# Weight rows in the order of the reference: short runs for gate and up, four quarter buffers for down

### What does this kernel compute?

```
x  = x + concat(conv_out, pool_out) @ w_out          # w_out 2048 x 2048
h  = rmsnorm(x, g_ffn)
glog = h @ w_rg + b_rg ; elog = h @ w_re + b_re      # 4 groups, 32 experts
group = argmax(glog); two best experts of the group, weights softmax(top2) * softmax(glog)[group]
for e in range(32):                                  # D_MODEL 2048, D_EXPERT 512
    a = silu(h @ w_gate[e]) * (h @ w_up[e])          # w_gate[e], w_up[e]: 2048 x 512
    y = y + gates[:, e:e+1] * (a @ w_down[e])        # w_down[e]: 512 x 2048
x = x + y
y_prompt, y_sample = rmsnorm(x, g_final)
```

### What was edited?

Gate and up are viewed as `"e (k p) f -> p e k f"`: partition p holds the channels p, 128 + p, 256 + p and so on. The four k-steps of a chunk are then four runs of 2 KiB in DRAM, 256 KiB apart, and in SBUF `wgu` is laid out k, then gate or up, then column. Down is viewed as `"e (q p) d"`: four transfers of 1 MiB with runs of 8 KiB, each into a buffer of its own with a semaphore of its own. TensorE waits for each quarter, and SyncE waits to refill each quarter only for that quarter's last use. All permuted views, the second gain `gfp` with its transfer, its semaphore and VectorE's wait for it are gone; `pgf`, which the router's weights already use, takes its place. Numbers and shapes of matmuls stay.

```diff
@@ -126,7 +126,6 @@
         pvT = sb("pvT", [P, 64])
-        gfp = sb("gfp", [P, KT])
@@ -214,16 +213,15 @@
         strow = words(arena, O_HT, 2 * DC, AK).rearrange("p (a c) -> p a c", a=2)
-        wgu = words(arena, 0, GU_WORDS).rearrange("p (c g k f) -> p c g k f", c=4, g=2, k=4)
...
-        wdn = [[words(arena, GU_WORDS + 2 * h * D, 2 * D) for h in range(2)],
-               [words(xT, 0, 2 * D), words(stage, 2 * D, 2 * D)]]
...
-        wgu_first = words(stage, D, D).rearrange("p (g k f) -> p g k f", g=2, k=2)
+        wgu = words(arena, 0, GU_WORDS).rearrange("p (k g f) -> p k g f", k=KT, g=2)
...
+        wdn = [[words(arena, GU_WORDS + q * D, D) for q in range(4)],
+               [words(xT, 0, D), words(xT, D, D), words(stage, 2 * D, D), words(stage, 3 * D, D)]]
...
+        wgu_first = words(stage, D, D).rearrange("p (k g f) -> p k g f", k=2, g=2)
...
         xTk = xT[:, :].rearrange("p (k t) -> p k t", k=KT)
-        x1p = x1r[:, :, :].rearrange("r t (k p) -> r t p k", k=KT)
@@ -241,7 +239,6 @@
         pv_in = sem("pv_in")
-        gfp_in = sem("gfp_in")
@@ -250,7 +247,7 @@
         gu_in = [sem(f"gu_in{c}") for c in range(4)]
-        wd_in = [[sem(f"wd_in{s}{h}") for h in range(2)] for s in range(2)]
+        wd_in = [[sem(f"wd_in{s}{q}") for q in range(4)] for s in range(2)]
@@ -342,9 +339,9 @@
         wpool = w_pool[0].rearrange("g (a p) d -> p (g a) d", p=P)
-        wgate = w_gate[0].rearrange("e (p k) f -> p e k f", p=P)
-        wup = w_up[0].rearrange("e (p k) f -> p e k f", p=P)
-        wdown = w_down[0].rearrange("e (h p j) d -> p e h j d", h=2, j=2)
+        wgate = w_gate[0].rearrange("e (k p) f -> p e k f", p=P)
+        wup = w_up[0].rearrange("e (k p) f -> p e k f", p=P)
+        wdown = w_down[0].rearrange("e (q p) d -> p e q d", p=P)
@@ -376,21 +373,17 @@
                 for g, src in ((0, wgate), (1, wup)):
-                    w = src[:, bass.DynSlice(e, 1), k:4 * c + 4, :].rearrange("p o k f -> p (o k f)")
-                    sp.dma_start(wgu[:, c, g, k - 4 * c:4, :].rearrange("p k f -> p (k f)"), w).then_inc(gu_in[c], 16)
+                    w = src[:, bass.DynSlice(e, 1), k:4 * c + 4, :].rearrange("p o k f -> p (o k) f")
+                    sp.dma_start(wgu[:, k:4 * c + 4, g, :], w).then_inc(gu_in[c], 16)
...
                 for g, src in ((0, wgate), (1, wup)):
-                    w = src[:, bass.DynSlice(e, 1), 0:2, :].rearrange("p o k f -> p (o k f)")
-                    sp.dma_start(wgu_first[:, g, :, :].rearrange("p k f -> p (k f)"), w).then_inc(first_in, 16)
...
-            def load_wd_part(e, s, h, j):
-                w = wdown[:, bass.DynSlice(e, 1), h, j, :].rearrange("p o d -> p (o d)")
-                sp.dma_start(wdn[s][h][:, j * D:(j + 1) * D], w).then_inc(wd_in[s][h], 16)
...
-            def load_wd(e, s, h):
-                w = wdown[:, bass.DynSlice(e, 1), h, :, :].rearrange("p o j d -> p (o j d)")
-                sp.dma_start(wdn[s][h], w).then_inc(wd_in[s][h], 16)
+                    w = src[:, bass.DynSlice(e, 1), 0:2, :].rearrange("p o k f -> p (o k) f")
+                    sp.dma_start(wgu_first[:, :, g, :], w).then_inc(first_in, 16)
...
+            def load_wd(e, s, q):
+                w = wdown[:, bass.DynSlice(e, 1), q, :].rearrange("p o d -> p (o d)")
+                sp.dma_start(wdn[s][q], w).then_inc(wd_in[s][q], 16)
@@ -408,20 +401,20 @@
                     sp.wait_ge(mix_ready, CT)
-                    load_wd_part(0, 0, 1, 1)
+                    load_wd(0, 0, 3)
...
                         sp.wait_ge(x1_ready[a], CT // 2)
-                    load_wd_part(1, 1, 0, 0)
+                    load_wd(1, 1, 0)
             sp.wait_ge(o_mm, KT - 2)
-            load_wd_part(1, 1, 1, 0)
-            load_wd_part(1, 1, 1, 1)
+            load_wd(1, 1, 2)
+            load_wd(1, 1, 3)
...
             load_first(1)
-            for h, j in ((0, 0), (0, 1), (1, 0)):
-                load_wd_part(0, 0, h, j)
+            for q in range(3):
+                load_wd(0, 0, q)
...
                 sp.wait_ge(x1_ready[a], CT)
-            load_wd_part(1, 1, 0, 1)
+            load_wd(1, 1, 1)
@@ -434,9 +427,9 @@
             def down(e, n, s):
-                for h in range(2):
-                    sp.wait_ge(wd_used, 4 * n + 2 * h - 6)
-                    load_wd(e, s, h)
+                for q in range(4):
+                    sp.wait_ge(wd_used, 4 * n + q - 7)
+                    load_wd(e, s, q)
@@ -683,10 +676,9 @@
                         for k in range(4 * c, 4 * c + 4):
-                            w = wgu_first[:, :, k, :] if s == 1 and k < 2 else wgu[:, c, :, k - 4 * c, :]
...
                                 last = pe.matmul(ps[4 + s][BLK * h:BLK * (h + 1), :], xgT[:, k, BLK * s:BLK * (s + 1)],
-                                                 w[:, :, 256 * h:256 * (h + 1)], start=(k == 0), stop=(k == KT - 1))
+                                                 (wgu_first if s == 1 and k < 2 else wgu)[:, k, :, 256 * h:256 * (h + 1)], start=(k == 0), stop=(k == KT - 1))
@@ -700,13 +692,12 @@
                         half, j = q // 2, q % 2
-                        if j == 0:
-                            pe.wait_ge(wd_in[s][half], 16 * i + 32)
+                        pe.wait_ge(wd_in[s][q], 16 * i + 16)
...
                                                  aT[:, j * P + BLK * half:j * P + BLK * (half + 1)],
-                                                 wdn[s][half][:, j * D + 1024 * h + 512 * m:j * D + 1024 * h + 512 * (m + 1)],
+                                                 wdn[s][q][:, 1024 * h + 512 * m:1024 * h + 512 * (m + 1)],
@@ -954,8 +945,7 @@
                     dve.wait_ge(act_chain, TT * o + t + 1)
-                    dve.tensor_copy(x1p[:, t, bass.DynSlice(32 * o, 32), :],
-                                    ps[2 + t][0:TR, :].rearrange("r (p k) -> r p k", k=KT)).then_inc(row_evac, 1)
+                    dve.tensor_copy(x1r[:, t, bass.DynSlice(512 * o, 512)], ps[2 + t][0:TR, :]).then_inc(row_evac, 1)
@@ -1028,10 +1018,9 @@
                 dve.tensor_tensor(xgT[:, 4 * b:4 * b + 4, :], ps[SELB[b]][:, :].rearrange("p (k s) -> p k s", k=4),
-                                  gfp[:, 4 * b:4 * b + 4, None].to_broadcast([P, 4, P]), ALU.mult).then_inc(xgT_ready, 1)
...
...
-            dve.wait_ge(gfp_in, 16)
+                                  pgf[:, 4 * b:4 * b + 4, None].to_broadcast([P, 4, P]), ALU.mult).then_inc(xgT_ready, 1)
...
@@ -1129,8 +1118,7 @@
                     dve.wait_ge(sl_ready, n + 1)
-                    dve.tensor_tensor(a_sb[:, :].rearrange("p (j f) -> p f j", j=2), sl_sb[:, :].rearrange("p (f j) -> p f j", j=2),
-                                      ps[4 + s][:, 256:512].rearrange("p (f j) -> p f j", j=2), ALU.mult).then_inc(a_ready, 1)
+                    dve.tensor_tensor(a_sb[:, :], sl_sb[:, :], ps[4 + s][:, 256:512], ALU.mult).then_inc(a_ready, 1)
@@ -1157,8 +1145,7 @@
                 dve.wait_ge(yg_in[2 * t], 16)
-                a3 = a.rearrange("r (p k) -> r p k", k=KT)
-                link(dve.scalar_tensor_tensor(out=a3, in0=a3, scalar=wt[:, 0, t:t + 1], in1=x1p[:, t, :, :], op0=ALU.mult, op1=ALU.add))
+                link(dve.scalar_tensor_tensor(out=a, in0=a, scalar=wt[:, 0, t:t + 1], in1=x1r[:, t, 0:D], op0=ALU.mult, op1=ALU.add))
@@ -1188,7 +1175,6 @@
             pool.dma_start(bias[:, NG:NR], b_re[0:1, :].to_broadcast([TR, NE])).then_inc(bias_in, 16)
-            pool.dma_start(gfp[:, :], g_ffn[0].rearrange("(p k) -> p k", p=P)).then_inc(gfp_in, 16)
```

### What did one profiled run look like?

How to read it: one execution, slowest core, us unless ns; L and a number is a source line. 1 busy time by engine, 2 the same in 40 slices (tenths; PEclk the granted TensorE clock), 3 DMA queues, 4 the chain that set the end, 5 groups by cost and what they waited for, 6 DMA issues and landing times.

```text
span 1413.8 us, 16591 instructions
## 1 busy us (share of the span) xinstructions
PE 1252.3 (89%) x6463; PEld 711.5 (50%) x6463; DVE 347.0 (25%) x685; ACT 130.1 (9%) x245; POOL 118.1 (8%) x166
## 2 busy tenths in 40 slices
PE   7999989999999999888998898998898998898850
PEld 6777767777874544344443344433344343344210
DVE  5099972111151210101101011010101101011117
ACT  3011013000010000000000000000000000000003
POOL 3022135000000000000000000000000000000004
PEclk7999999999999999999999999999999999999985
DMA  9244332566359999999999999999999999999964
GB/s 247 89 162 134 119 119 77 204 238 237 119 194 362 423 423 424 423 423 421 423 422 423 425 422 422 421 423 424 422 423 422 424 422 422 421 422 421 374 202 125
DMA packets 100772, 464.58 MB, mean 329 GB/s; under 512 B 10079, under 2 KB 52191, under 8 KB 62099
## 3 DMA queue, kind: packets, MB, share of 16 engines
q1 hardware_dynamic: 95200, 455.93, 80.9%
q0 software_dynamic: 5392, 7.86, 1.8%
q10 hardware_dynamic: 155, 0.45, 0.1%
HBM read 456.67 MB, written 20.80 MB: 338 GB/s over the span
## 4 chain that ended last, share of the span: by engine, by line
DMA 51%; PE 34%; issue 7%; DVE 6%; SPq 1%; ACT 0%; ACTq 0%; DVEq 0%; POOLq 0%
DMA arena<-in_w_up_dram 48%; PE bank L544 13%; PE bank L688 13%; PE bank L707 3%; DVE arena L918 3%; PE bank L667 2%; DMA stage<-in_w_in_dram 2%; DVE arena L1161 1%; SPq L380 1%; PE bank L602 1%; DVE tn L865 0%; PE bank L619 0%; PE bank L572 0%; DMA arena<-expert_rows 0%; PE bank L616 0%
## 5 line engine op out<-in xcount | busy, mean ns | idle before, releaser
L688 PE MATMUL bank<-arena,stage 128*64 128x512 f32 x1920 | 429.6, 595 | 74.1 <-DMA arena<-in_w_up_dram 74.1
L544 PE MATMUL bank<-arena,stage 128*128 128x288 f32 x1280 | 317.6, 410 | 2.3 <-DMA stage<-in_w_in_dram 2.3
L688 PEld LDWEIGHTS bank<-arena,stage 128*64 128x64 f32 x1920 | 139.3, 137 | 356.8 <-issue 293.3
L544 PEld LDWEIGHTS bank<-arena,stage 128*128 128x128 f32 x1280 | 243.7, 191 | 69.2 <-DMA stage<-in_w_in_dram 2.7
L667 PEld LDWEIGHTS bank<-x1w,x1r 96*128 96x128 f32 x1536 | 174.0, 192 | 26.0 <-issue 26.0
L667 PE MATMUL bank<-x1w,x1r 96*128 96x128 f32 x1536 | 180.2, 277 | 0.0
L1132 DVE TENSOR_TENSOR a_sb<-sl_sb,bank 128x256 f32<-128x256 f32 x32 | 19.4, 605 | 504.7 <-ACT sl_sb L817 504.7
L707 PE MATMUL bank<-arena,aT 128*64 128x512 f32 x512 | 113.4, 595 | 8.5 <-ACT aT L819 8.5
L1273 POOL DMA_INDIRECT expert_rows<-ysb,cur_d x32 | 31.3, 978 | 882.1 <-DVE ysb L1141 880.7
L918 DVE SCALAR_TENSOR_TENSOR arena<-arena,wdw 128x256 f32<-128x256 f32 x240 | 103.0, 502 | 0.0
L1141 DVE COPY ysb<-bank 128x512 f32<-128x512 f32 x32 | 22.1, 691 | 261.4 <-PE bank L707 261.4
(11 more groups left out here) (214 smaller groups left out, 522.6 us busy)
## 6 DMA issues: line engine op xcount, KB each, us to landing
arena<-in_w_gate_dram SPq DMA_DIRECT2D x112, 1024.0 KB, 16.8
arena<-in_w_up_dram SPq DMA_DIRECT2D x112, 1024.0 KB, 25.7
arena<-in_w_down_dram SPq DMA_DIRECT2D x30, 2048.0 KB, 21.7
xT<-in_w_down_dram SPq DMA_DIRECT2D x15, 2048.0 KB, 24.1
stage<-in_w_down_dram SPq DMA_DIRECT2D x15, 2048.0 KB, 25.5
stage<-in_w_in_dram SPq DMA_DIRECT2D x12, 2048.0 KB, 8.0
stage<-in_w_out_dram SPq DMA_DIRECT2D x8, 2048.0 KB, 8.1
stage<-in_w_gate_dram SPq DMA_DIRECT2D x16, 512.0 KB, 18.9
```

What stands on the lines that cost most here:

```text
L544: last = pe.matmul(ps[bank][:, 0:NTOK], wsl[a][:, k, cc * P:(cc + 1) * P], rhs[:, k, :], start=(n == 0), stop=(n == KT - 1))
L688: last = pe.matmul(ps[4 + s][BLK * h:BLK * (h + 1), :], xgT[:, k, BLK * s:BLK * (s + 1)], w[:, :, 256 * h:256 * (h + 1)], start=(k == 0), ...
```

### What were the times without the change?

| | |
|---|---|
| median of 3 runs | 1416.38 us (1415.66 to 1418.11) |
| the profiled execution | 1415.66 us |
| its span, first to last instruction | 1413.8 us |
| TensorE busy in the span | 1252.3 us, 89% |
| moved by the DMA engines | 464.58 MB, mean 329 GB/s |

### What was expected?

The DMA engines were taken to bound the kernel until expert 30's last chunk. Packets +53.7, idle gaps -3.1, row copies -1.0, `a_sb` -0.4 and last sum -4.1 gave +45.1 us: 1461.5, range 1438 to 1490.

### Faster or slower?

The edit cost 3.2% of the run time.

The changed kernel is slower: 1459.93 us median (1458.68 to 1462.64, 4 runs) against 1416.19 us (4 runs beside it), a ratio of 1.0316 with a 95% interval of 1.0299 to 1.0334, +43.7 us. The forecast was 1461.5.

The account below looks back on a forecast made before the run.

Parts of the forecast that it names:

- What bounds the kernel: Expert stage up to expert 30's last chunk: DMA engines at 421 to 425 GB/s, TensorE waiting for up weights.
- The price of a packet: Gate, up and down loads: 5968 more packets an engine at 9 ns beyond their bytes, +53.7 us.
- the fit: Least squares over 375 windows of the kernel before: 160.6, 311.3 and 612.1 ns for 4, 8 and 16 KiB packets.
- The gap at 440 us: Before down's refill, SyncE waits for a quarter, not half, of expert 0's down product; a 1.85 us gap goes.
- The free-packet rival: Weight loads: 2 KiB runs load at the ceiling, only the gains remain, -7.4 us, 1409; chance 0.05.
- Expert 31's loads are hidden: After 1327.53: 24 us of loads grow by some 1.4 us, which room in the DMA traffic hides.
- the two plain `a_sb`: VectorE behind expert 30's last chunk: two copies without stride on the path, 419 ns for 605, -0.4 us.
- The last sum, -4.1 us: VectorE at the kernel's end: three sums without strides, 2.35 us each, -1.37 each.
- Row copies, -1.0: VectorE's `rows`, 691 ns for 1029: three of twelve lie on the path to the routing, -1.0 us.
- SyncE's queue: Dry-queue rival in the expert stage: more packets meet the queue's limit, engines empty, +28 us, 1489; chance 0.07.
- TensorE's wait for up weights: Idle before the gate-and-up matmuls (L688) grows from 74 us to about 130.
- The total: Whole kernel: 53.7 - 3.1 - 1.0 - 0.4 - 4.1 = +45.1 us, median 1461.5.

Follow-up runs that it names:

- twelve-and-four kernel: The kernel before with gate and up in two chunks of twelve and four k-steps; 1426.09 us, ratio 1.0068.

### Why was the prediction right, and where its steps missed?

- **What bounds the kernel** (the DMA engines at a flat ceiling, TensorE waiting for up weights): right. In the middle of the expert stage the DMA share is 1.00 to 1.07 in both kernels and in nine of the ten tried beside them. The one with strided weight loads left this regime (share 0.92), and the one with twelve k-steps is at its edge.
- **The price of a packet,** taken at 9 ns between 7.3 and 10.5: 9.3 to 9.6 ns from bytes not moved. By landings it is a little less: from 638.38 to 1280.23 us the last chunk of every second expert came 10 times in 64.19 us each, 3.45 us over twice 30.37, for 400 more packets an engine 8.6 ns. The forecast up to expert 30's last chunk was +49.6; +49.0 was measured. The estimate was good since it lay between two points measured on either side, 1 KiB and 4 KiB. The Trainium skill has a rate for rows of 4 KiB too (DMA: Bandwidth & Descriptors, iDMA fabric — 4 AXI ports for 8 engines, asymmetric across TPBs), 408.7 GB/s for one load stream issued from SyncE; the fit's 160.6 ns a packet is 408 GB/s, and the trace agrees.
- **The gap at 440 us goes:** right; the share there is 0.97 where it was 0.63.
- **The free-packet rival:** wrong for this kernel, already between 8 and 4 KiB, where 423 GB/s became 416. The Trainium skill's 512 bytes (DMA: Bandwidth & Descriptors, Specifications), read as a length from which packets cost nothing, would have given it; the measurement decides.
- **Expert 31's loads are hidden:** missed. I took 24 us of loads growing by 1.4 us. The last down quarter landed at 1410.20, 33.7 us after the first matmul of expert 30's last chunk. The weight load for the last eight matmuls stood 1.07 us for it, and the end of the product came some 0.4 us later than without. This took up the 0.4 us that the two plain `a_sb` gave (421 ns, forecast 419), so the stretch stayed at 35.7 us. In the kernel before some engines were ahead of others: while the pieces of expert 30's last chunk were still on their way (issued at 1301.29, landed at 1327.39 us), the DMA share was 0.66, so a third of the engines' time was already free:

```profile
1315.00:1320.00 5.00, 5.00 (x26) 1.62 (x24) 0.00 (x0) 1.28 (x1) 1.16 (x2) 1.00 0.66 254
```

  That the held issues now keep the engines closer together would explain it, but this was not tested.
- **The last sum, -4.1 us:** mis-sized; the stretch behind the last down matmul became 2.5 us shorter. The plain form is as fast as forecast, 2.35 us (L1148, twice of three times). What was missed is that VectorE, being faster, then waits for the gathered rows: idle before the two sums of a tile it has 10.7 + 0.9 us, where it had 9.5 + 0.0. The L1148 of 6.08 us is not the cause. VectorE came to it after GpSimd had begun its multiplication of the tile before (4.50 us, from 1428.48), and stood until that was through; but the kernel before had such a wait too, one sum later. There VectorE's L1161 came first, GpSimd's multiplication took 7.89 us instead of 4.50, and the L1165 behind it took 6.40 us instead of 2.35. In the groups the two sums together go from 22.3 to 17.8 us busy:

```profile
L1161 DVE SCALAR_TENSOR_TENSOR arena<-arena,wt,x1r 96x2048 f32<-96x2048 f32 x3 | 11.2, 3740 | 9.5 <-DMA arena<-expert_rows 9.4 <-DVE rs L867 0.2
L1165 DVE SCALAR_TENSOR_TENSOR arena<-arena,wt 96x2048 f32<-96x2048 f32 x3 | 11.1, 3696 | 0.0
```

  and in the changed kernel, beside the line of L1148 above:

```profile
L1152 DVE SCALAR_TENSOR_TENSOR arena<-arena,wt 96x2048 f32<-96x2048 f32 x3 | 7.0, 2341 | 0.9 <-DMA arena<-expert_rows 0.9
```

  4.5 us less busy and 2.1 us more idle make up 2.4 of the 2.5 us. The Trainium skill (SBUF — State Buffer, SBUF: two separate sides) describes one port pair that VectorE, when it reads two operands from SBUF, and GpSimd, when it reads SBUF, hold exclusively, whoever starts first; both traces agree.
- **Row copies, -1.0:** 680 ns, forecast 691; TensorE's first selection begins at 404.35 us, where it began at 405.66.
- **SyncE's queue:** that it would fill was seen, with a chance of 0.07 that the engines run dry by it. It filled and they did not. That the chain would then name SyncE was missed: I had expected it to show the up weights still.
- **TensorE's wait for up weights:** forecast to grow from 74 to about 130 us; 95.7 was measured. The matmuls themselves took the rest: gate and up are busy 27.7 us more (457.3 us, 429.6 before), 621 ns on the mean, as the granted clock falls after some of the waits. 16 matmuls at 1371.18 took 5.35 us, the next 16 took 3.67. Wait and work together grew by 49.3 us, which is the growth of the DMA engines' time: the slower matmuls lay beside it and cost nothing that could be seen.
- **The total:** the steps of the profiled execution add up to +49.0 + 0.05 - 2.5 = +46.6 us, 1.5 over the forecast of 45.1; the medians differ by 43.7, 1.4 under it. That 1461.5 lies so near to 1459.93 is in part luck, since the two small gains that failed to come (0.4 and 1.6 us) are hidden by the spread of the executions.

### What carries over to other kernels?

When a stream of weights is what a kernel waits for, count its packets: run length on the shorter of the two sides, and here some 9 ns for each on each engine beyond its bytes, which is 1.5% of the packet's own time at 16 KiB, 3% at 8 KiB and 11% at 2 KiB. Put a permutation of channels where it is cheap, in an engine's strided copies that nobody waits for, and keep it out of TensorE's weight loads. Lengthen the runs only as long as the buffers come free in time: eight k-steps of sixteen gained 3.8 us, twelve lost 9.8.

### What did the runs show of the hardware that was not expected?

- The price of a packet is the same between 1 and 16 KiB within a nanosecond or two (8.1 to 9.6 ns from bytes not moved), and it doesn't matter whether DRAM or SBUF cuts the run (239.49 and 239.56 MB in the same 600 us).
- SyncE is held at issue when many packets are in front of it, 2.4 us in the median for a gate load against 0.33 us, without loss in these kernels, whose order of loads is fixed. The chain then names SyncE, and the DMA share tells that it isn't the cause.
- After a wait of 2.3 us (changed kernel, at 1371) and of over 3 us (twelve-and-four kernel, at 870) TensorE's granted clock in the next 5 us was 0.67 and 0.66, that is, part of it at 1.2 GHz. But the length of the wait does not settle it: of the changed kernel's 25 waits of 2.1 to 2.9 us before a chunk, 13 were followed by slower matmuls and 12 were not. None of its shorter waits was, and none of the waits of the kernel before, which were 1.7 us at most.
- A stationary operand of 96x128 with a step of 16 columns took 310 ns to load, against 192 ns without, at a granted clock of 1.00 as of 0.50.
